# Two directions of a scan half a step apart, and one projection beside an earlier tile's experts

## The edit

The first part gives every scan step a tick for each direction. In the sample groups direction 1 runs 8 steps (half a tile) behind direction 0, so one direction alone is there for 8 steps at either end. Each engine's `scan` becomes two generators, merged by tick; on ScalarE both directions now have the same order of operations. The second part ends tile 3's stretch of ticks at the end of group 2's projection instead of at the end of group 1's mixing, and begins tile 4's there. In tile 3's part of that projection the weighted sums of experts are VectorE's, as they were beside tile 4.

```diff
 def scan_ticks(r):
     l, tiles = GROUPS[r]
-    return [(("sc", r, "go"), 3.0), *((("sc", l * TILES + s, name), 2.3) for s in tiles for name in SCAN), (("sc", r, "met"), 0.1)]
+    steps = [(l * TILES + s, name) for s in tiles for name in SCAN]
+    behind = len(SCAN) // 2 if len(tiles) > 1 else 0
+    ticks = [(("sc", r, "go"), 3.0)]
+    for i in range(len(steps) + behind):
+        for d, n in ((0, i), (1, i - behind)):
+            if 0 <= n < len(steps):
+                it, name = steps[n]
+                ticks.append((("sc", it, f"{name}.{d}"), 1.15))
+    return ticks + [(("sc", r, "met"), 0.1)]
...
-            (3, TICK["mx", 3, "smd"] + 1, TICK["mx", 1, "met"], 7, 58),
-            (4, TICK["mx", 1, "met"] + 1, TICK["mx", 2, "met"], 7, 58),
+            (3, TICK["mx", 3, "smd"] + 1, TICK["ip", 2, "met"], 7, 58),
+            (4, TICK["ip", 2, "met"] + 1, TICK["mx", 2, "met"], 7, 58),
...
 def work_beside():
-    beside, now, heavy = {}, "", True
+    beside, now, it = {}, "", 0
     for ev in ORDER:
         if ev[0] == "m":
             (stage, _, name), _ = TICKS[ev[1]]
             if stage == "mx":
-                now = "products" if name in PRODUCTS and not heavy else ""
+                now = "products" if name in PRODUCTS and it not in (0, 4, 5) else ""
             else:
-                now = stage if heavy else ""
+                now = stage if it in (0, 3, 4, 5) and name != "met" else ""
         elif ev[0] == "e" and ev[1] < DEPTH * TILES:
-            heavy = ev[1] in (0, 4, 5)
-            beside[ev[1] * PAIRS + ev[2]] = now
+            it = ev[1]
+            beside[it * PAIRS + ev[2]] = now
     return beside
...
-                for k, s in enumerate(tiles):
-                    it = l * TILES + s
-                    links = [linker(ve, s_dve[d], it) for d in both]
-                    yield TICK["sc", it, "k1"]
-                    for d in both:
-                        b, L = sc[d], links[d]
+                def way(d):
+                    for k, s in enumerate(tiles):
+                        it = l * TILES + s
+                        L = linker(ve, s_dve[d], it)
+                        yield TICK["sc", it, f"k1.{d}"]
+                        b = sc[d]
...
+                yield from merged(way(0), way(1))
```

## The computation

```python
def _layer(x, cond, st, ...):
    mod = silu(cond) @ w_ada + b_ada
    sh1, sc1, g1, sh2, sc2, g2 = split(mod, 6)
    u = _ln(x) * (1 + sc1) + sh1
    mix, new_st = _mixer(u, st, w_in, ...)   # projection (1024 x 3136), convolution, forward and
                                             # backward scans (GLA, mLSTM, SSD), output projection
    x = _ln(ALPHA * x + g1 * mix) * ln1_w + ln1_b
    u = _ln(x) * (1 + sc2) + sh2
    x = _ln(ALPHA * x + g2 * _peer(u, ...)) * ln2_w + ln2_b

def _peer(u, wq, keys, pu, pv):              # 8 heads, top 16 of 128 x 128 keys each
    ...
    act = gelu(einsum('thkd,td->thk', pu[ib], xb)) * gb
    return einsum('thk,thkd->td', act, pv[ib])
```

## Baseline

| | us |
|---|---|
| median of 3 runs | 4492.02 (4489.72 to 4495.4) |
| profiled execution | 4486.99, span 4485.2 |
| TensorE busy | 3358.3 (75%) |
| VectorE busy | 3219.7 (72%) |
| GpSimd busy | 2133.5 (48%) |
| ScalarE busy | 1077.0 (24%) |
| moved by DMA | 1613.66 MB, mean 360 GB/s |

### Profiler output for the unedited kernel

How to read it: one execution, slowest core, us unless ns; L and a number is a source line. 1 busy time by engine, 2 the same in 40 slices (tenths; PEclk the granted TensorE clock), 3 DMA queues, 4 the chain that set the end, 5 groups by cost and what they waited for, 6 DMA issues and landing times.

```text
span 4485.2 us, 39146 instructions
## 1 busy us (share of the span) xinstructions
PE 3358.3 (75%) x11012; PEld 1776.8 (40%) x11012; DVE 3219.7 (72%) x7113; ACT 1077.0 (24%) x2687; POOL 2133.5 (48%) x1816
## 2 busy tenths in 40 slices
PE   6688786777777777765686697856777777777776
PEld 4345564424333323324442366633343333333222
DVE  2368687768868868967767477958688687688555
ACT  2102443122122122123312134511222222222211
POOL 0107665454444444466657465635444444445433
PEclk8899778888988998988698898878899899989999
DMA  8979768799999999999899796677999999999998
GB/s 307 367 272 404 285 231 301 288 357 396 406 420 399 411 421 398 409 403 399 313 354 348 276 375 225 233 286 249 413 394 412 416 400 410 416 395 414 422 421 346
DMA packets 355545, 1613.66 MB, mean 360 GB/s; under 512 B 48720, under 2 KB 94160, under 8 KB 226048
## 3 DMA queue, kind: packets, MB, share of 16 engines
q0 software_dynamic: 241920, 1342.28, 75.4%
q1 hardware_dynamic: 109152, 266.68, 16.0%
q10 hardware_dynamic: 4256, 2.20, 0.2%
HBM read 1571.72 MB, written 39.30 MB: 359 GB/s over the span
## 4 chain that ended last, share of the span: by engine, by line
DVE 32%; DMA 27%; PE 26%; issue 8%; POOL 3%; ACT 2%; SPq 1%; DVEq 0%; ACTq 0%; POOLq 0%
DMA big<-in_experts,big 20%; DVE big L1626 10%; PE bank L2319 10%; PE bank L2293 3%; DVE big L1612 3%; PE bank L2064 3%; PE bank L2264 2%; POOL big L2454 2%; DMA big<-in_peer_u,big 2%; PE bank L2059 1%; DVE big L1527 1%; DVE big L1525 1%; DMA big<-in_w_in 1%; DVE big L1524 1%; DVE big L1526 1%
## 5 line engine op out<-in xcount | busy, mean ns | idle before, releaser
L2319 PE MATMUL bank<-big 128*128 128x512 f32 x4056 | 2063.4, 657 | 684.7 <-ACT big L1925 639.6
L1626 DVE CUSTOM_DVE_ANT_0 big<-big 128x1024 f32<-128x1024 f32 x1280 | 1548.9, 1229 | 492.6 <-DMA big<-in_experts,big 422.5
L2454 POOL DMA_INDIRECT big<-in_experts,big x880 | 1051.2, 1195 | 1258.6 <-PE bank L2319 1106.7
L2319 PEld LDWEIGHTS bank<-big 128*128 128x128 f32 x4056 | 804.8, 208 | 1867.3 <-issue 1000.2
L2460 POOL DMA_INDIRECT big<-in_peer_v,big x400 | 487.6, 1219 | 395.6 <-PE bank L2319 207.1
L2451 POOL DMA_INDIRECT big<-in_peer_u,big x400 | 466.0, 1165 | 377.6 <-issue 287.3
L1925 ACT ACTIVATE big<-big 128x128 f32<-128x128 f32 x1014 | 362.1, 396 | 801.8 <-DVE big L1597 686.3
L1931 ACT ACTIVATE big<-big 128x2 f32<-128x2 f32 x640 | 130.3, 204 | 1490.6 <-DVE big L1626 1460.7
L1612 DVE SCALAR_TENSOR_TENSOR big<-big 128x1024 f32<-128x1024 f32 x257 | 330.1, 1285 | 16.7 <-DMA big<-in_peer_v,big 3.2
L2064 PE MATMUL bank<-big 128*128 128x256 f32 x960 | 221.3, 391 | 25.1 <-DMA big<-in_w_in 17.5
L2059 PE MATMUL bank<-big 128*128 128x128 f32 (+1 forms) x768 | 220.0, 446 | 1.8 <-DVE big L1229 1.3
(11 more groups left out here) (255 smaller groups left out, 3036.2 us busy)
## 6 DMA issues: line engine op xcount, KB each, us to landing
big<-in_w_ada SPq DMA_DIRECT2D x24, 2048.0 KB, 12.7
big<-in_w_in SPq DMA_DIRECT2D x48, 1024.0 KB, 9.1
big<-modd SPq DMA_DIRECT2D x34, 512.0 KB, 21.8
big<-in_w_out SPq DMA_DIRECT2D x16, 1024.0 KB, 15.3
big<-in_peer_wq SPq DMA_DIRECT2D x16, 1024.0 KB, 28.9
big<-in_experts,big POOLq DMA_INDIRECT x880, 10.6
y_d<-big SPq DMA_DIRECT2D x20, 512.0 KB, 7.1
big<-y_d SPq DMA_DIRECT2D x20, 512.0 KB, 11.2
```

The lines of the kernel that those rows point to most:

```text
L1626: v_.tensor_tensor_reduce(ring[:, j, 0:D], ring[:, j, 0:D], EU[it % 2], 1.0, 0.0, ALU.mult, ALU.add, DOT[:, n % 16:n % 16 + 1]).then_inc(e ...
L2319: i = mm(ps[4 + h][:, :], DG[:, q % DIAGS * P:(q % DIAGS + 1) * P], ring[:, n % RING, D + 512 * h:D + 512 * h + 512], start=first, stop=last)
L2454: g_.indirect_dma_start(ring[:, n % RING, :], None, io["experts"], offset(N)).then_inc(e_gat[n % RING], 16)
```

## Expected

Bounds in turn: transfers beside the second layer's prompt projection, no longer transfers in the prompt's scan and mixing, VectorE closest in the sample scans. 4492 - 24 (move) - 4 (stagger) = 4464 us, range 4428 to 4498.

## On the chip

The edit cost 1.5% of the run time.

The kernel became slower: 4560.39 us (median of 4, 4555.33 to 4568.28) against 4493.71 us of the kernel before in the same session, a ratio of 1.0146 (95% interval 1.0128 to 1.0165), 66 us.

The account below looks back on a forecast made before the run.

Parts of the forecast that it names:

- 24 us gained by the move: Tile 4's scan and mixing: more expert slots use a bit under half of 55 us unused transfer time, -24 us.
- 4 by the stagger: Both sample scans: about nothing net from ends and filled idle time, leaning to a few us gained, -4 us.
- half a tile, 25 us: Ends of each sample scan, where one direction runs alone: half of a 50 us tile added, 25 us.
- 12 and 37 us: Sample scans of layers two and one: VectorE's filled idle time, taken at two thirds of 18 and 55 us.
- fills VectorE's idle time in a tile with the other direction's other half: Sample scans: pairing unlike halves uses VectorE's idle time, 24% in layer one and 9% in layer two.
- fewer collisions on ScalarE and TensorE: Sample scans: the reason given for leaning from about nothing to -4 us.
- its two terms: Prompt's scan and mixing: 55 us unused transfer time to fill; tile 3's mixing, with fewer slots, leaves transfers idle.
- 55 us of unused transfer time: Prompt's second scan and mixing: 24 and 31 us unused, from 291 and 347 against 411 GB/s.
- a bit under half: Share of the 55 us counted as gained, given VectorE's extra slots and tile 3's idle transfers: -24 us.
- The way to the other side: Half tile paid fully in both sample scans, tile 3 grows by tile 4's loss: about 4520 us; slower, chance 0.15.

## Afterwards

### Why the prediction was wrong

The forecast was 4464 us: 24 us gained by the move (the prompt's second projection laid beside tile 3's experts, tile 4's left to the scan and mixing behind it), 4 by the stagger (direction 1 of a sample scan half a tile behind direction 0). It became 4560, ratio 1.0146. Both parts lose. With the stagger alone the kernel took 29 us more (ratio 1.0065, 1.0048 to 1.0082). The move cost 12 us in one run alone (1.0026, 1.0003 to 1.0048) and 33 us with the changed code and the offset at 0 (1.0073, 1.0051 to 1.0095). The sum, 41 to 62 us, holds most of the 66 us measured. For the move the traces agree better than the times: all that it changes lies between the choice of tile 3's experts and layer two's sample scan, which took 1154 to 1168 us in the four traces with the move and 1128 to 1139 in the four without, 28 us more in the mean.

**The stagger: what it adds came out near its forecast, what it was to give back did not come.** The prediction put half a tile, 25 us, at the ends of each sample scan against 12 and 37 us that filling VectorE's idle time would return. Measured, one direction is alone for 22 us at the start and 21 at the end of layer two's scan; both together replace some 28 us of a paired half tile, so about 15 us are added. The scans themselves grew by a little more: they took 244.5 and 237.2 us with the stagger alone, and 226.4 and 218.3 us with the same code and no offset, 18 and 19 us less; with the move in both kernels the offset adds 28 and 23 us. Nothing came back: in layer two a tile with both directions took 55.5, 56 and 56.5 us at offsets of 0, 8 and 16 steps, and in layer one 57.1 us without the offset and 56.7 with 8 steps (with the move in both, 54.8 and 59.4). That is the main cause of this half of the loss: a ramp at both ends, paid twice, and no faster middle.

**The step that failed there** was that the stagger "fills VectorE's idle time in a tile with the other direction's other half". The idle time was taken for room without asking what VectorE waits for. In the 80 us of layer one's scan where its 19 us idle were read, TensorE is busy for 74.94 us, so there TensorE and not VectorE came closest to bounding the scan. Nor is that window typical: over the whole of that scan VectorE is idle for 17% (busy for 195.03 of 236.2 us) and not 24, so that even by the prediction's own sum it was 27 us and not 37. In layer two VectorE did come closest, 91.17 of 100 us, but with TensorE right behind it at 87.62. There the chain that ended last (the work followed back from the end, at each step to what released it) shows what took over: in the scan before it runs over VectorE for 107 and over TensorE for 68 of 201 us, with both parts over TensorE for 133, VectorE for 54 and ScalarE for 30 of 238. VectorE's waits for the last matmuls of a tile rose from 7.0 to 19.8 us (9.0 with the new code and no offset). In the two middle tiles the chain before is VectorE's for 66 and TensorE's for 26 of 100 us; with the new code TensorE has 62, 75 and 69 of 111 to 113 us at offsets of 0, 8 and 16 steps, the most of any engine each time, so the new code had turned it over before any offset. An offset gives TensorE no less to do; that its load holds these 56 us a tile (it is busy for 83 to 89% of them) fits all three offsets, but a scan with less TensorE work was not run, so it is argued, not shown.

**ScalarE collided more, not less.** The 4 us that the stagger was to gain in the sum stood for fewer collisions on ScalarE and TensorE. ScalarE's loads of function tables, 1.28 us each, rose from 23 in each sample scan to 37 in layer one's and 30 in layer two's; with the offset at 0 they stay at 23. That is 27 us more work for ScalarE, some of it on the chain.

**TensorE's clock went the wrong way too.** In the stretch where direction 0 was alone TensorE was busy for 15.91 of 28 us at a granted clock of 0.57, close to the lower of its two levels, 1.2 of 2.4 GHz. Over layer two's whole sample scan the mean fell to 0.73 from 0.84 (0.82 and 0.83 in the two traces of the new code without the offset), and the same matmuls (1127 records in each trace) were busy for 201.1 us, before for 174.7. The page "TensorE: Matmul & The Clock Gate" of the Trainium skill, section "HAM oscillation — how this bites in real kernels", describes a kernel whose matmuls wait for a transfer between groups, are throttled in the wait and start each group slowly. This trace agrees in that the clock is 0.57 where direction 0 is alone, against 0.85 in a window of both, though the waits here are for other engines and no transfer. At the end, with direction 1 alone, it is 0.76. How much of the loss is this clock and how much the time alone as such was not separated.

**The move: the mechanism was seen, its two terms were mis-sized.** The prediction read 55 us of unused transfer time from two means, 291 GB/s over the prompt's scan and 347 over its mixing, and let more slots use a bit under half, less what tile 4's mixing would lose in its turn: 24 us net. The count of slots came out as forecast, 96 in that scan and mixing against 67.5, 1.4 times as many. But inside the prompt's mixing there is little unused transfer time to use. Two windows of the kernel before, ahead of the selection of experts and in it (us, busy by engine, clock, DMA share, GB/s):

```profile
2231.00:2291.00 60.00, 46.29 (x110) 21.77 (x111) 36.37 (x63) 14.51 (x33) 34.37 (x31) 0.87 1.03 409
2331.00:2391.00 60.00, 42.45 (x78) 17.10 (x77) 57.55 (x174) 7.44 (x26) 45.81 (x38) 0.84 0.93 345
```

The first is full on transfers with VectorE at 36 of 60 us; the second has transfers to spare, 345 GB/s, but VectorE at 57.55 of 60; and between the two, from 2298 to 2323, TensorE is busy for 24.31 of 25 us at 238 GB/s. A mean of 347 over both suggests room in each and there is hardly any: an extra slot costs a transfer in the one or a VectorE operation in the other. So the prompt's mixing grew by 56 us for 22.5 slots, 2.5 us each, about the price of a megabyte at 409 GB/s. Counted against 409 GB/s, the prompt's scan and mixing had 52 us of unused transfer time before and have 44 now: 8 us were used.

**And the stretch that gave slots away did not shrink at that price.** Tile 4's mixing lost 38 slots and 62 us, 1.6 us a slot, because with fewer slots transfers no longer bound it from about 1706 us on. Windows of the kernel after, in the second part of that mixing, before the selection of experts and in it:

```profile
1706.00:1756.00 50.00, 34.61 (x76) 14.19 (x76) 34.38 (x57) 10.96 (x23) 16.50 (x14) 0.90 0.84 309
1756.00:1806.00 50.00, 43.16 (x196) 28.11 (x196) 41.21 (x126) 9.97 (x26) 17.20 (x15) 0.90 0.81 306
1806.00:1831.00 25.00, 16.44 (x37) 6.60 (x37) 23.95 (x82) 4.30 (x14) 10.73 (x10) 1.00 1.00 410
1831.00:1856.00 25.00, 17.15 (x27) 6.49 (x27) 23.95 (x80) 2.91 (x10) 5.62 (x6) 0.80 0.84 312
1856.00:1881.00 25.00, 16.88 (x35) 6.71 (x34) 24.62 (x35) 4.30 (x14) 12.88 (x9) 0.93 0.87 322
```

In the first two no engine is full, but the mixer's own steps run one behind the other: the chain that ended last goes over VectorE for 50 and over TensorE for 43 of these 100 us. In the selection VectorE is at 23.95 to 24.62 of 25 us, and transfers fall to 312 GB/s. From 1706 us on no transfer stands on the chain; over the whole of that mixing it has 46 us of transfers in 277, before 131 in 339. Over the whole of that mixing the unused transfer time is 277 x (1 - 358/409) = 35 us, where it was nothing before: more than the 24 us that were hoped for as gain, and four times the 8 us that the move put to use. The slots bought 62 us and cost 82 elsewhere; that is the main cause of the move's loss. Giving the weighted sums beside the projection to TensorE left the time at 4517.94 us, so VectorE's share of those sums is not it. Only in part explained is that the way from the choice of the prompt's second experts to layer two's sample scan also came out longer in the traces with the move, 334 to 340 us against 321 to 327 in those without: two more slots run there, which at 2.5 us each would be 5 of some 12 us (an estimate).

**The way to the other side** that the prediction named, the half tile paid in full in both scans and tile 3 growing by what tile 4 loses, 4520 us, was the right one. It was priced at 28 us in all, and a slower kernel given a chance of 0.15; it cost 66. The page "Perfetto Trace Analysis" of the Trainium skill, section "Identifying the Most-Contended Engine", names as the most-contended engine the one with the highest occupancy (with measures of their own for transfers and TensorE). Here that holds only in windows as short as the stages inside a stretch: over the prompt's mixing no engine was above 76% (VectorE, 151.74 of 200 us), and its parts were full on different things, one of them on transfers.

### What to carry to other kernels

Before moving work into a stretch whose mean rate shows room, cut the stretch into windows of its inner stages: unused transfer time beside a full VectorE was no room here, and the stretch that gives work away saves only what its own limit lets go. An offset between two chains adds a stretch at either end in which one is alone; it can pay only if some engine's waiting in the middle is for something other than another engine that is itself nearly full, so read the busy time of every engine there and the chain that ended last, not only the engine that was suspected, and read them over whole tiles. Time a scheme with its offset at zero first, and trace it: it separates the cost of the new code from that of the offset.

### What the runs showed of the hardware

The granted TensorE clock over the same 1127 matmul records of layer two's sample scan was 0.84 in the kernel before and 0.73 after, and their busy time 174.7 and 201.1 us, which no count of instructions would show. In the two sample scans together, ScalarE loaded its function tables 67 times at 1.28 us with the offset of 8 steps, 46 times without. With both directions in step, layer two's sample scan took from 199.4 to 218.3 us in five traces, each of another kernel; the three with the old scan code took 199.4 to 211.0, the two with the new code 215.0 and 218.3. So of the 37 us read from the first pair of traces, some 21 are the offset's (237.8 and 237.2 us against 218.3 and 215.0), and the rest goes with the new code.
